# A running sum of squares carried through the norms of a fused two-block network, and a bias table stored head by head

### Which function is being tuned?

```python
def rms_norm(x, w):
    xf = x.astype(jnp.float32)
    y = xf * lax.rsqrt(jnp.mean(xf * xf, -1, keepdims=True) + RMS_EPS)
    return (y * w.astype(jnp.float32)).astype(x.dtype)
...
    for i in range(DEPTH):          # 2
        j = i // N_MIXERS
        a_in = rms_norm(hs, norm_w[i, 0])
        if i % N_MIXERS == 0:
            mix = gated_deltanet(a_in, ...)
        else:
            mix = mlstm(a_in, ...)
        hs = hs + keep * rms_norm(mix, norm_w[i, 1])
        f = conv_ffn(rms_norm(hs, norm_w[i, 2]), ffn_w_up[i], ...)
        hs = hs + keep * rms_norm(f, norm_w[i, 3])
```

### Which lines change?

At the start, one row of the sums that the first norm has in PSUM is copied to SBUF by ScalarE and turned onto partitions by four one-column matmuls. At every later boundary the sum just computed is kept and serves as the old stream's sum at the next. The `energy` tasks are gone. As the token window shifts by 14 at one boundary, the groups of tokens become 16 to 143, 144 to 271, 14 to 15, and 0 to 13: four groups at gdn and f0 (three before), three at ml (the boundary with 258 tokens). The table is written by eight transfers, one per head, each as soon as its head is copied.

```diff
+TQ = [(16, 128), (144, 128), (14, 2), (0, 14)]
...
+        def tile_of(q, n):
+
+            o, W_ = TQ[q]
+            return o - T + n, W_
+
+        GROUPS = {T: 4, N + 2: 3, N: 2}
+        TI = {x: 4 * q for q, x in enumerate(("s1", "r1", "u0", "s2", "r2", "u1"))}
...
+        ENERGY = {"gdn": ("u1", "u0"), "f0": ("u0", "u1"), "ml": ("u1", "u0")}
...
             def tally(out, src, n):
-                for j, o in enumerate((0, 128, 256)):
-                    W_ = min(128, n - o)
-                    t = mm(out[0:W_, j:j + 1], src[:, o:o + W_], ones[:, 0:1], False, False)
+                for q in range(GROUPS[n]):
+                    o, W_ = tile_of(q, n)
+                    t = mm(out[0:W_, q:q + 1], src[:, o:o + W_], ones[:, 0:1], False, False)
                 return t
...
-            def tokens_out(b, col, n):
-                for j, o in enumerate((0, 128, 256)):
-                    W_ = min(128, n - o)
-                    t = mm(psum[b][:, o:o + W_], tin[0:W_, col + j:col + j + 1].broadcast_to([W_, 128]), ident[0:W_, 0:W_])
+            def tokens_out(b, x, n):
+                for q in range(GROUPS[n]):
+                    o, W_ = tile_of(q, n)
+                    t = mm(psum[b][:, o:o + W_], tok(x)[0:W_, q:q + 1].broadcast_to([W_, 128]), ident[0:W_, 0:W_])
                 return t
...
-                for x, _ in enumerate(d):
-                    if x == 40 and name == "f0":
-                        spawn(("energy", "f0"))
+                for _ in d:
                     yield
...
-                spawn(("energy", "ml"))
                 yield from dense("mli", ("ml_w_in", 0), cols[1:8], KD, both(aH, aL), T, need, freed, m0=1)
-                yield from until("energy", "ml")
...
                 b = bg.get("energy", "gdn")
-                frame(psum[b][:, 0:3], True)
-                for k in range(KD):
-                    tally(psum[b][:, 0:3], sq[:, k], T)
-                frame(psum[b][:, 0:3], False).then_inc(*inc(("nA", "gdn")))
+                frame(psum[b][:, 0:4], True)
+                w.wait_ge("nar")
+                for q in range(4):
+                    o, W_ = tile_of(q, T)
+                    mm(psum[b][0:W_, q:q + 1], gx[0:1, o:o + W_], ones[0:1, 0:1], False, False)
+                frame(psum[b][:, 0:4], False).then_inc(*inc(("nA", "gdn")))
...
                 root("in", T, None)
+                a(gx[0:1, :], psum[0][0:1, 0:T], ACT.Copy).then_inc(*inc(("nar",)))
                 highs("in", T)
...
                 w.wait_ge("u", mix, 3)
-                w.wait_ge("nAc", mix)
-                tt(u, u, tin[:, 15:18], ALU.add).then_inc(*inc(("u", mix, 4)))
+                tt(u, u, tok(ENERGY[mix][0], n), ALU.add).then_inc(*inc(("u", mix, 4)))
...
             def rel():
...
-                for _ in range(9):
-                    yield
-                w.wait_ge("rrep", 7)
-                pool.dma_start(scr.rearrange("h p n -> p h n"), rrep).then_inc(*inc(("r1",), by=16))
+                yield
+                yield
+                for h in range(8):
+                    if h < 7:
+                        yield
+                    w.wait_ge("rrep", h)
+                    pool.dma_start(scr[h], rrep[:, h, :]).then_inc(*inc(("r1", h), by=16))
```

More of the change, by code:

```diff
@@ L59 @@
     ("norm_pe", "nA nS1 nS3 nrb nRb"),
-    ("norm_act", "nsq nmx nsc naq ts1 ts2"),
+    ("norm_act", "nsq nmx nsc nar ts1 ts2"),
     ("norm_dve", "nsb nAc tr1 tr2 u tu"),
-    ("norm_pool", "nap npq"),
+    ("norm_pool", "npq"),
     ("ffn_act", "fi fs fH"),
@@ L78 @@
 RST = {n: (i + 1) % 2 for i, n in enumerate(("in", "gdn", "f0n", "f0", "mln", "ml", "f1n", "f1", "xn0", "x0"))}
-MIX = {"f0": ("f0n", T, 0), "ml": ("mln", N + 2, LATE)}
+TQ = [(16, 128), (144, 128), (14, 2), (0, 14)]
 class Events:
@@ L338, in build @@
         dum = sb("dum", [128, 8])
-        tin = sb("tin", [128, 18])
+        tin = sb("tin", [128, 24])
         rsts = [sb("rst0", [128, T]), sb("rst1", [128, T])]
-        ARENA = 25160
+        ARENA = 25152
         base = nc.sbuf_base
@@ L406, in quad, with tok @@
             return ap[32 * q:32 * (q + n)]
+        def tile_of(q, n):
[3 more added lines that the diff above has]
+        TI = {x: 4 * q for q, x in enumerate(("s1", "r1", "u0", "s2", "r2", "u1"))}
+        def tok(x, n=T):
+            return tin[:, TI[x]:TI[x] + GROUPS[n]]
+        ENERGY = {"gdn": ("u1", "u0"), "f0": ("u0", "u1"), "ml": ("u1", "u0")}
         xt = al(3, D)
@@ L665, in stat @@
                     t.then_inc(*inc(("stat", i)))
-                    st0["free"] = [("ssq", i)]
+                    st0["free"] = [("ssq", i)] + ([("nar",)] if i == "in" else [])
             def lend():
@@ L716, in products @@
                 b = bank["nS3", name][0]
-                return psum[b][:, 0:3], psum[b][:, 3:6]
+                return psum[b][:, 0:4], psum[b][:, 4:8]
             def mix_sums(name, key, K, rhs, n, need):
@@ L728, in mix_sums @@
                             b = bg.get("nS3", name)
-                            outs = (psum[0][:, 0:3], *products(name))
-                            frame(psum[0][:, 0:3], True)
-                            frame(ps("nS3", name)[:, 0:6], True)
+                            outs = (psum[0][:, 0:4], *products(name))
+                            frame(psum[0][:, 0:4], True)
+                            frame(ps("nS3", name)[:, 0:8], True)
                             for q, src in enumerate((sq, sc, sb2)):
@@ L749, in add_norm @@
                 w.wait_ge("nsq", mix, 7)
-                tally(psum[0][:, 0:3], sq[:, 7], n)
-                frame(psum[0][:, 0:3], False).then_inc(*inc(("nS1", mix)))
+                tally(psum[0][:, 0:4], sq[:, 7], n)
+                frame(psum[0][:, 0:4], False).then_inc(*inc(("nS1", mix)))
                 b = bank["nS3", mix][0]
@@ L755, in add_norm @@
                     tally(products(mix)[x], src[:, 7], n)
-                frame(psum[b][:, 0:6], False).then_inc(*inc(("nS3", mix)))
+                frame(psum[b][:, 0:8], False).then_inc(*inc(("nS3", mix)))
                 bg.put(b, ("u", mix, 2))
@@ L760, in add_norm @@
                 w.wait_ge("tr1", mix)
-                tokens_out(b, 3, n).then_inc(*inc(("nrb", mix)))
+                tokens_out(b, "r1", n).then_inc(*inc(("nrb", mix)))
                 bg.put(b, ("pmm", i, 3))
@@ L764, in add_norm @@
                 w.wait_ge("tr2", i)
-                tokens_out(b, 12, n).then_inc(*inc(("nRb", i)))
+                tokens_out(b, "r2", n).then_inc(*inc(("nRb", i)))
                 bg.put(b, ("nm", i, 3))
[L768 to L772, removed]
-                frame(psum[b][:, 0:3], True)
[L774 to L779, removed]
             def lead(outs, rhs, n, need):
@@ L1627, in tensor @@
             run({"main": main, "gates": gates, "core": core, "vtr": vtr, "inv": inv, "tri": tri, "out": out, "rel": rel, "mls": mls,
-                 "mem": mem, "index": index, "heads": heads, "mheads": mheads, "att": att, "matt": matt, "regain": regain, "energy": energy})
+                 "mem": mem, "index": index, "heads": heads, "mheads": mheads, "att": att, "matt": matt, "regain": regain})
         def scalar(act, run, dry):
@@ L1676, in add_norm @@
                 w.wait_ge("nS1", mix)
-                a(tin[:, 0:3], psum[0][:, 0:3], ACT.Sqrt, bias=V("eps", 0), scale=1.0 / D).then_inc(*inc(("ts1", mix)))
+                a(tok("s1", n), psum[0][:, 0:GROUPS[n]], ACT.Sqrt, bias=V("eps", 0), scale=1.0 / D).then_inc(*inc(("ts1", mix)))
                 w.wait_ge("tu", mix)
-                a(tin[:, 9:12], tin[:, 6:9], ACT.Sqrt, bias=V("eps", 0), scale=1.0 / D).then_inc(*inc(("ts2", i)))
+                a(tok("s2", n), tok(ENERGY[mix][1], n), ACT.Sqrt, bias=V("eps", 0), scale=1.0 / D).then_inc(*inc(("ts2", i)))
                 highs(i, n)
[L1682 to L1686, removed]
-                yield
-                yield
             def lead(tiles):
@@ L1756, in core @@
                     w.wait_ge("At", g - 1, 0)
-                else:
-                    w.wait_ge("nA", "gdn")
                 a(sq[:, 0:4, :], qkT[g % 3][:, :, :], ACT.Square).then_inc(*inc(("tsq", g)))
@@ L2297, in add_norm @@
             def add_norm(mix, i, n, hs, g):
-                r, u, R2, S3 = tin[:, 3:6], tin[:, 6:9], tin[:, 12:15], ps("nS3", mix)
+                r, u, S3, q = tok("r1", n), tok(ENERGY[mix][1], n), ps("nS3", mix), GROUPS[n]
                 w.wait_ge("ts1", mix)
-                dve.reciprocal(r, tin[:, 0:3]).then_inc(*inc(("tr1", mix)))
+                dve.reciprocal(r, tok("s1", n)).then_inc(*inc(("tr1", mix)))
                 w.wait_ge("nS3", mix)
                 w.wait_ge("tr1", mix)
-                tt(u, S3[:, 0:3], r, ALU.mult).then_inc(*inc(("u", mix, 1)))
+                tt(u, S3[:, 0:q], r, ALU.mult).then_inc(*inc(("u", mix, 1)))
                 w.wait_ge("u", mix, 1)
-                stt(u, S3[:, 3:6], 2.0, u, ALU.mult, ALU.add).then_inc(*inc(("u", mix, 2)))
```

(9 more changed lines are left out.)

### What does the profiler show before the change?

The page is one execution under the profiler, slowest core; times in us unless marked ns, Lnnn a source line. Parts: engine busy times, 40 slices in busy tenths (PEclk is TensorE's granted clock), DMA queues, the critical chain, the costliest instruction groups (busy, mean ns, idle before and its releaser), DMA issues.

```text
span 1700.9 us, 35108 instructions
## 1 busy us (share of the span) xinstructions
PE 1614.3 (95%) x14227; PEld 1512.8 (89%) x14227; DVE 1111.4 (65%) x2284; ACT 951.0 (56%) x2010; POOL 349.6 (21%) x394
## 2 busy tenths in 40 slices
PE   7998998998999999899899999999999899999999
PEld 6987887898889999797789999889999888899998
DVE  3866686566587864654769874766666556766663
ACT  5653564456266653444547664547676454567754
POOL 3331222233043321200304320202201100031010
PEclk8997897899799999798779999999999999999999
DMA  4420222134248554243236565544445545454452
GB/s 161 149 76 3 75 76 64 31 113 145 81 154 205 183 182 140 94 133 97 77 110 198 189 209 177 185 146 156 141 149 158 166 138 160 138 174 127 153 169 87
DMA packets 62368, 228.31 MB, mean 134 GB/s; under 512 B 6912, under 2 KB 7056, under 8 KB 62080
## 3 DMA queue, kind: packets, MB, share of 16 engines
q1 hardware_dynamic: 59792, 217.67, 40.8%
q0 software_dynamic: 1552, 6.88, 1.7%
q10 hardware_dynamic: 864, 1.52, 0.2%
HBM read 221.86 MB, written 4.19 MB: 133 GB/s over the span
## 4 chain that ended last, share of the span: by engine, by line
PE 81%; DVE 9%; ACT 5%; issue 3%; POOL 2%; DMA 1%; SPq 0%; ACTq 0%; DVEq 0%; POOLq 0%
PE ps L586 78%; PE ps L590 2%; DVE splitL L2233 2%; DVE arena L2241 2%; ACT splitH L1639 1%; ACT arena L1644 1%; DVE mixT L2238 1%; DVE arena L2238 1%; ACT L1644 1%; POOL mixT L3040 1%; DVE arena L2249 1%; ACT sq L1644 1%; POOL sq L3040 1%; DVE mixT L2241 0%; DMA sq<-mem_scratch 0%
## 5 line engine op out<-in xcount | busy, mean ns | idle before, releaser
L2233 DVE TENSOR_TENSOR splitL<-ring,splitH 128x512 fp32r<-128x512 f32 x767 | 561.2, 760 | 247.0 <-ACT splitH L1639 238.5
L586 PE MATMUL ps<-aH,splitH 128*128 128x272 f32 (+2 forms) x2232 | 664.9, 299 | 11.8 <-DVE arena L2249 5.7
L586 PE MATMUL ps<-aH,splitL 128*128 128x272 f32 (+2 forms) x2232 | 643.4, 289 | 0.0
L586 PE MATMUL ps<-aL,splitH 128*128 128x272 f32 (+2 forms) x2232 | 627.3, 287 | 0.0
L1639 ACT ACTIVATE splitH<-ring 128x512 fp32r<-128x512 f32 x824 | 479.8, 622 | 140.3 <-PE ps L586 125.6
L586 PEld LDWEIGHTS ps<-aH,splitH 128*128 128x128 f32 x2232 | 431.4, 193 | 31.3 <-issue 17.2
L586 PEld LDWEIGHTS ps<-aH,splitL 128*128 128x128 f32 x2232 | 431.8, 193 | 0.0
L586 PEld LDWEIGHTS ps<-aL,splitH 128*128 128x128 f32 x2232 | 422.5, 192 | 0.4
L586 PE MATMUL ps<-arenaR,splitH 128*128 128x256 f32 (+2 forms) x1856 | 357.5, 293 | 15.6 <-DVE arenaR L2238 8.1
L586 PEld LDWEIGHTS ps<-arenaR,splitH 128*128 128x128 f32 x1856 | 297.9, 195 | 18.4 <-issue 8.4
L586 PE MATMUL ps<-arenaR,splitL 128*128 128x256 f32 (+2 forms) x928 | 268.3, 289 | 0.0
(11 more groups left out here) (194 smaller groups left out, 1313.2 us busy)
## 6 DMA issues: line engine op xcount, KB each, us to landing
ring<-wst SPq DMA_DIRECT2D x412, 512.0 KB, 3.7
rel_scratch<-arena POOLq DMA_DIRECT2D x1, 2044.0 KB, 21.7
arena<-x SPq DMA_DIRECT2D x2, 512.0 KB, 5.1
arena<-mem POOLq DMA_DIRECT2D x2, 512.0 KB, 4.3
mem_scratch<-arena POOLq DMA_DIRECT2D x1, 1024.0 KB, 6.7
arena<-rel_scratch POOLq DMA_DIRECT2D x1, 1024.0 KB, 9.0
sq<-mem_scratch POOLq DMA_DIRECT2D x1, 1024.0 KB, 6.5
out<-arena ACTq DMA_DIRECT2D x4, 256.0 KB, 2.1
```

The source lines that it names most:

```text
L586: return pe.matmul(out, lhsT, rhs, start=start, stop=stop)
L2233: dve.tensor_tensor(lo, raw, hi.bitcast(F32), ALU.subtract).then_inc(*inc(("lo_dve", q)))
```

### What were the times without the change?

| what | value |
|---|---|
| median of 3 runs | 1701.3 us (1695.62 to 1703.68) |
| the profiled execution, its span | 1702.73 us, 1700.9 us |
| PE (matmul) / PEld (weight load) busy | 1614.3 us (95%) / 1512.8 us (89%) |
| DVE / ACT / POOL busy | 1111.4 us (65%) / 951.0 us (56%) / 349.6 us (21%) |
| chain that ended last, by engine | PE 81%, DVE 9%, ACT 5%, issue 3%, POOL 2%, DMA 1% |
| mean granted TensorE clock | 0.935 of full |
| store of the bias table | one issue, 2044.0 KB, 21.7 us to landing |

### What did the forecast say?

The prediction took TensorE to set the pace, so only its work and waits count. Savings of 4.5 us and additions of 4.6 us cancel, with no new clock fall charged, giving 1701 us, range 1694 to 1707.

### Did it help?

The edit saved 0.78% of the run time.

The changed kernel takes 1690.0 us (median of 7 runs, 1684.12 to 1692.41) against 1703.08 us for the kernel before (7 runs, 1695.62 to 1707.35). The ratio is 0.9922, with a 95% interval of 0.99 to 0.9945: 13 us faster. TensorE's busy time fell by 9.0 us (1614.3 to 1605.3), GpSimd's by 14.6 us (349.6 to 335.0).

What follows compares the result with a forecast made beforehand.

Steps and rivals of the forecast that it cites:

- cost about 10 matmuls each: Two helper tasks, in f0 and ml: removing them saves about 10 matmuls each at 0.15 us, 1.5 us each.
- all else hides behind TensorE: Where f0's helper runs and the table is stored: ScalarE squares, seven GpSimd additions and the store are worth little by themselves.
- The start: Kernel start: eight small matmuls replace 48 one-column ones, so the first tile ends only about 1.5 us earlier.
- the last rounded pair limits the gain: Kernel start: the last pair is rounded only from 29.47, for 0.66 us, limiting the gain to about 1.5 us.
- The added groups: Two of three boundaries: a fourth group in nine tallies each, 3.1 us, plus broadcast pairs, about 1.5 us; 4.6 us added.
- The store: Table store in f0: eight stores in place of one touch nothing that TensorE waits for.
- The rival that the prediction named: Cheaper idling at low clock and shorter feed-forward waits give 1691 us; chance 0.13 for faster by over 0.5%.

### Why was the prediction wrong?

The prediction was 1701 us, no change, with 1694 to 1707 us as its range. The kernel before takes 1703.08 us and the changed one 1690.0 us, ratio 0.9922 (0.99 to 0.9945).

**The main cause.** The old kernel recomputed a sum of squares in a side task inside ml. In TensorE's order that task's tally came up 4.60 us before GpSimd had finished the additions. TensorE stood still from 713.5 to 718.1 us, ran the tally, and came back at the lower of its two clock levels, 1.2 and 2.4 GHz (matmuls of 0.43 us instead of 0.29, granted clock 0.72 from 712 to 724). Between the same two large matmuls on either side there lie 11.14 us before and 2.65 us in the changed kernel: 8.5 us. With this task alone left out of the old kernel, it was 7.5 us faster (ratio 0.9956, 0.9941 to 0.9971). With all of the task kept and only its tally moved about 7 us later in TensorE's order, it was still 5.8 us faster (0.9966, 0.995 to 0.9982), so most of the cost was the wait with the clock lost behind it. The rest is, in that kernel's trace, the tally's own 1.5 us and 1.5 us for matmuls at the low clock some 3 us behind it. With this task put back into the changed kernel its trace has a stop of 4.58 us at the same place again, but the time rose by only 3 to 5 us (ratio 0.9949, 0.9932 to 0.9967); why not by 8 is open.

**The step that failed** is that the helper tasks "cost about 10 matmuls each", 1.5 us, as all else hides behind TensorE. That was read from windows in f0, where TensorE was busy for every microsecond, and carried over to ml unread. It held for f0, where the tally and its frames stand without a wait from 498.31 to 499.56 us (TensorE's timeline of the kernel before):

```profile
498.31 0.28 PE L586 MATMUL ps<-cst_sb 1*128 1x3 f32 x2
498.51 0.74 PE L586 MATMUL ps<-cst_sb,mixT 128*128 128x1 f32 x6
499.18 0.38 PE L586 MATMUL ps<-cst_sb 1*128 1x3 f32 x2
```

The stretch of f0 around them takes 31.61 us with them and 30.55 without, 1.1 us less. The term missed the ml task by seven microseconds (8.5 us in place of 1.5), as it had no wait in it. A row among the windows of the kernel before pointed there (start:end, us, busy by PE, PEld, DVE, ACT, POOL, then granted clock, DMA share, GB/s; PE is busy for 0.88 of 4.00 us, GpSimd for 2.77):

```profile
715.00:719.00 4.00, 0.88 (x4) 0.88 (x4) 1.30 (x2) 0.94 (x2) 2.77 (x4) 0.73 0.81 318
```

It could pass for part of a boundary, but the boundary before it had ended by 698.7, from where on the projection tiles of ml ran at full rate.

**Why the additions were late in ml and not in f0.** The seven additions took 7.06 us in f0 and 11.59 in ml. In ml one of them alone took 5.56 us, from 709.76: just while VectorE made eight rounding splits without a gap (VectorE's timeline of the kernel before):

```profile
709.84 4.89 DVE L2233 TENSOR_TENSOR splitL<-ring,splitH 128x512 fp32r<-128x512 f32 x8
```

With those splits held back the seven took 6.52 us and TensorE did not wait for them, but it then stopped 2.99 us for the splits, and the kernel took the same time (ratio 1.0001, 0.9986 to 1.0017). The Trainium skill, "SBUF — State Buffer", section "SBUF: two separate sides", says that a VectorE instruction with two SBUF inputs and a GpSimd instruction that reads SBUF exclude each other for a whole instruction. The traces agree that they exclude each other; here the addition was kept out for a run of eight instructions, not for one of 0.67 us.

**The start.** A gain of 1.5 us was expected from replacing 48 one-column matmuls by eight small ones. Up to the 101st large matmul the two traces with the new start take 41.86 and 42.33 us, the five with the old one 43.96 to 45.32: about 2.6 us between the means, while the five old ones differ by 1.4 us among themselves. No run isolates the start. The term was too small by some 1.1 us. That the last rounded pair limits the gain was right in part; what the prediction left out of the sum is that the clock came back earlier (granted 0.91 from 29 to 40 us, against 0.77).

**The added groups** of tokens at two boundaries were priced at 4.6 us. The first boundary takes 50.36 and 47.45 us with them, and 46.73 to 49.68 without; the second 32.94 and 35.75, and 33.42 to 34.84. The same code differs by 3 us between traces here, as the low clock lasts longer or shorter, so traces with the same granted clock have to be compared. At the first boundary those with 0.82 take 47.45 us with the groups and 46.73 to 46.78 without, those with 0.76 take 50.36 with and 49.68 without: 0.7 us. At the second, those with 0.70 to 0.71 take 35.75 with and 34.62 to 34.84 without: about 1.0 us. So the groups cost about 1.7 us, an estimate from these traces, and the term was too large by 2.9.

**The store.** That it is worth nothing was right: with the store alone split in the old kernel, the ratio was 0.9997 (0.9986 to 1.0008).

**The rival that the prediction named**, 1691 us by the clock at the start and shorter waits in the feed-forward stage, came near the time by luck: the start gave 2.6 us and the feed-forward stage 1.1, while ml, which it did not name, gave 8.5.

Summed: 8.5 in ml, 2.6 at the start, 1.1 in f0, less about 1.7 for the groups, make 10.5 us of the measured 13 (the interval is 9.4 to 17 us). The last third of the matmuls took 1.9 us less on average in the two traces of the changed forms (440.95 and 439.67 against 441.87 to 442.62); no run isolates that, and its cause is open.

### What carries over to other kernels?

A side task's cost is not its own work but where its result stands in the order of the engine that sets the pace: look for the wait in front of that instruction, at every place where the task runs, since the same task cost 1.1 us in one stage and 8.5 in another. Removing a task can win several times its busy time on that engine (here 8.5 us for a tally that takes 1.3 at full clock), for the stop is followed by matmuls at the low clock. Before pricing a few microseconds at a stage's end, compare traces whose granted clock there is the same. Where the work must stay, moving the consuming instruction later in the order gets most of it back without touching the work; holding up the engine that disturbs the task may only move the stop.

### What did the runs show of the hardware?

One GpSimd addition of 128 x 258 took 0.73 us when VectorE did nothing and 5.56 to 5.58 us in four traces in which VectorE ran eight two-input splits of 0.67 us back to back: it was kept out of the whole run. Under single VectorE instructions with gaps between them the same additions took 0.73 to 1.11 us, and VectorE's were the longer too (a scan of 1.15 us, which took 0.71 in the traces without the additions).

TensorE's clock fell without a stop of TensorE as well: in the kernel with the tally moved later TensorE was busy for all of the time from 712 to 726 us, and the granted clock was 1.00 from 719 to 722 and 0.65 from 722 to 726, behind the tally, nine projection matmuls and ten matmul instructions of few rows or columns. With the task left out the last nineteen ran without such a fall.
